# Output projections, gates and their sum laid out by feature, values copied tile by tile, and five pieces of work moved at the kernel's seams

### Which function is being tuned?

```python
# first block; h is the normed x, proj = h @ w_in split into dq, dk, dv, gates, ...
o_diff = causal_multimap_attention(dq, dk, dv, weights, scale)   # "diff", then norm and silu gate
o_mla = causal_multimap_attention(mq, mk, mv, ones, scale)       # "mla", then silu gate
merged = (sigmoid(g_diff) * (o_diff @ w_proj_diff)
          + sigmoid(g_mla) * (o_mla @ w_proj_mla))
x = x + merged @ w_out
...
# second block: z = rms_norm(x) @ w_in_first; dilated attention ("dil") on q, k, v of z,
# a recurrence over chunks on the other columns of z ("streams"), then a feed-forward part
```

### What was edited?

The gates ("g") and the proj products swap their operands: the weights become the stationary side and 512 tokens the moving side, so a tile holds 128 features and 512 tokens. The sum MG then has its features on the partitions already; ScalarE and VectorE split it straight from SBUF, and its 64 transposes go. The tiles of w_out wait for the first four blocks of the last column group, then for the last four, in place of one wait for all. The number of products stays.

At the seams: the k projection starts in bank 6 instead of bank 0; behind the last v tile three weight units are split instead of four; the values mV of mla are copied as each tile ends; no unit is split behind the last k2 half and behind the first two steps of dil; and the splits of the last stream move into the first step of the chunks.

```diff
+LAST_STREAM = ("z", "g", 1)
...
+        def pe_block_steps(pe, key, x, us, last, emptied):
+            b = bank[key] = allb.next()
+            wait_all(pe, free[b])
+            cols, tok = block_of(x)
+            for j, (u, wh, wl) in enumerate(us):
+                pe.wait_ge(*w_lo[u])
+                for k in range(2):
+                    e = j == 3 and k == 1
+                    pe.mm(Bk[b], wh[:, k, cols], AH[:, 2 * j + k, tok], j + k == 0, False)
+                    pe.mm(Bk[b], wh[:, k, cols], AL[:, 2 * j + k, tok], False, False)
+                    m = pe.mm(Bk[b], wl[:, k, cols], AH[:, 2 * j + k, tok], False, e)
...
+        def block_of(x):
+            return slice(128 * (x % 4), 128 * (x % 4) + 128), slice(512 * (x // 4), 512 * (x // 4) + 512)
...
-                W.pump((name, s), times=2 if beside else 1)
+                W.pump((name, s), times=2 if beside else 0 if name == "dil" and s < 2 else 1)
...
-        MG = R[:, 8192:16384].rearrange("p (t d) -> p t d", t=8)
+        MG = R[:, 8192:16384].rearrange("p (c s) -> p c s", c=8)
...
+        def sum_at(buf, c, x):
+            return buf[:, 4 * c + x % 4, block_of(x)[1]]
...
-            allb.ids, allb.i = list(range(8)), -1
+            allb.ids, allb.i = list(range(8)), 5
             free[6] = free[7] = [ms_sum["h", 7]]
             us = W.take4(pe, "k")
...
-                pe_tokens(pe, ("v", t), 512, t, us, [], t == 7, out_act["v", t])
+                pe_tokens(pe, ("v", t), 512, t, us, [], t == 7, out_act["v", t], units=3)
...
-                        yield from pe_tokens_steps(pe, key, 512, t, us, [], t == 7, out_act[key])
+                        yield from pe_block_steps(pe, key, t, us, t == 7, out_act[key])
...
-                        wait_all(pe, free[b] + [t_lo["o", 1, t, 0] if kind else t_lo["o0", t]])
-                        tok = slice(128 * t, 128 * t + 128)
+                        cols, tok = block_of(t)
+                        wait_all(pe, free[b] + [t_lo["o", 1, t // 4 * 4 + 3, 0] if kind else t_lo["o0", t // 4 * 4 + 3]])
...
-                                pe.mm(Bk[b], OH[kind][:, 2 * j + k, tok], wh[:, k, :], j + k == 0, False)
-                                pe.mm(Bk[b], OH[kind][:, 2 * j + k, tok], wl[:, k, :], False, False)
-                                m = pe.mm(Bk[b], OL[kind][:, 2 * j + k, tok], wh[:, k, :], False, j + k == 2)
+                                pe.mm(Bk[b], wh[:, k, cols], OH[kind][:, 2 * j + k, tok], j + k == 0, False)
+                                pe.mm(Bk[b], wh[:, k, cols], OL[kind][:, 2 * j + k, tok], False, False)
+                                m = pe.mm(Bk[b], wl[:, k, cols], OH[kind][:, 2 * j + k, tok], False, j + k == 2)
...
-                        elif kind and n >= 2:
-                            parts(("m", (n - 2) // 8, (n - 2) % 8), MG[:, (n - 2) % 8, 512 * ((n - 2) // 8):512 * ((n - 2) // 8) + 512], 4,
-                                  [merged[(n - 2) // 8, (n - 2) % 8]])
...
-            for t in (6, 7):
-                parts(("m", 1, t), MG[:, t, 512:1024], 4, [merged[1, t]])
-            wait_all(pe, [t_lo["m", 1, 7, 0]])
...
-                    pe_tokens(pe, ("out", c, t), 512, t, us, [], t == 7, out_dve["out", c, t], units=2 if c else 4)
+                    pe_tokens(pe, ("out", c, t), 512, t, us, [t_lo["m", 1, t // 4 * 4 + 3]], t == 7, out_dve["out", c, t], units=2 if c else 4)
...
-                    free[pe_half(pe, ("k2", c, s_), u, 128, s_, s_ == 1)] = [out_act["k2", c, s_]]
+                    free[pe_half(pe, ("k2", c, s_), u, 128, s_, s_ == 1, units=0 if c == 3 and s_ else 1)] = [out_act["k2", c, s_]]
...
-            act.wait_ge(*mm_done["mv", 7])
-            for t in range(8):
+            for t in range(8):
+                act.wait_ge(*mm_done["mv", t])
                 act.act(mV3[:, t, :], Bk[at("mv", t)], ACT.Copy).then_inc(*out_act("mv", t))
...
+            def first_part_m(c, x):
+                wait_all(act, [merged[c, x], mm_done["proj", 1, 1, x // 4 * 4 + 3] if c else mm_done["proj", 1, 0, 7]])
+                act.act(sum_at(AH, c, x), sum_at(MG, c, x), ACT.Copy).then_inc(*t_hi("m", c, x))
...
-                    W.hi(act, (*key, s_))
+                    if (*key, s_) != LAST_STREAM:
+                        W.hi(act, (*key, s_))
...
             def first(t):
                 z = t % 2
+                if t == 0:
+                    W.hi(act, LAST_STREAM)
                 yield
...
             def parts_m(n):
-                dve_parts(dve, ("m", n // 8, n % 8), 4, n % 8, lo=4 * (n // 8))
+                c, x = n // 8, n % 8
+                dve.wait_ge(*t_hi["m", c, x])
+                dve.tt(sum_at(AL, c, x), sum_at(MG, c, x), sum_at(AH, c, x).bitcast(F32), ALU.subtract).then_inc(*t_lo("m", c, x))
```

More of the change, by code:

```diff
@@ L573, in pe_tokens, with pe_half @@
             W.pump(key, times=units if last else 1)
-        def pe_half(pe, key, unit, m, s_, last, waits=(), amid=None):
+        def pe_block_steps(pe, key, x, us, last, emptied):
[9 more added lines that the diff above has]
+                    m = pe.mm(Bk[b], wl[:, k, cols], AH[:, 2 * j + k, tok], False, e)
+                    if e:
+                        m.then_inc(*mm_done(*key))
+                    elif last and k == 1:
+                        m.then_inc(*w_used(u))
+                if last:
+                    W.done(u, (mm_done, key) if j == 3 else (w_used, u))
+                if j == 3:
+                    free[b] = [emptied]
+                yield
+        def block_of(x):
+            return slice(128 * (x % 4), 128 * (x % 4) + 128), slice(512 * (x // 4), 512 * (x // 4) + 512)
+        def pe_half(pe, key, unit, m, s_, last, waits=(), amid=None, units=1):
             u, wh, wl = unit
@@ L590, in pe_half @@
                 W.done(u, (mm_done, key))
-            W.pump(key)
+            W.pump(key, times=units)
             return b
@@ L1080, in tensor @@
                     key = ("g", 1, kind, t)
-                    pe_tokens(pe, key, 512, t, us, [], t == 7, out_act[key], units=2 if kind else 4)
+                    for _ in pe_block_steps(pe, key, t, us, t == 7, out_act[key]):
+                        pass
+                    W.pump(key, times=(2 if kind else 4) if t == 7 else 1)
                     if kind == 0 and t < 2:
@@ L1787, in before_mla @@
             def before_mla(s):
-                for t in {16: range(3), 17: range(3, 8)}.get(s, ()):
+                for t in {16: range(4), 17: range(4, 8)}.get(s, ()):
                     split_o0(t)
+            def first_part_m(c, x):
+                wait_all(act, [merged[c, x], mm_done["proj", 1, 1, x // 4 * 4 + 3] if c else mm_done["proj", 1, 0, 7]])
+                act.act(sum_at(AH, c, x), sum_at(MG, c, x), ACT.Copy).then_inc(*t_hi("m", c, x))
             act_attention(act, "mla", before=before_mla)
@@ L1804, in scalar @@
                         elif kind and n >= 3:
-                            act_parts(act, ("m", (n - 3) // 8, (n - 3) % 8), 4, (n - 3) % 8, lo=4 * ((n - 3) // 8))
-            for t in (5, 6, 7):
-                act_parts(act, ("m", 1, t), 4, t, lo=4)
+                            first_part_m((n - 3) // 8, (n - 3) % 8)
+            for x in (5, 6, 7):
+                first_part_m(1, x)
             fa = 0
@@ L1819, in final_line @@
                 fa += 1
-            final_banks = [t_lo["m", 1, 7, 0]]
+            final_banks = [weighted[1, 1, 7]]
             for c in range(2):
@@ L2292, in vector @@
                         w = back_at[kind, c, t]
-                        dve.tt(w if kind else MG[:, t, 512 * c:512 * c + 512], Bk[at("proj", *key)], w, ALU.mult).then_inc(*weighted(*key))
+                        dve.tt(w if kind else sum_at(MG, c, t), Bk[at("proj", *key)], w, ALU.mult).then_inc(*weighted(*key))
                         n = 8 * c + t
@@ L2475, in stream @@
                 for s_ in range(2):
-                    W.lo(dve, (*key, s_))
+                    if (*key, s_) != LAST_STREAM:
+                        W.lo(dve, (*key, s_))
                     wait_all(dve, [z_out[(*key, s_)]] + list(waits))
@@ L2567, in first @@
                 yield
+                if t == 0:
+                    W.lo(dve, LAST_STREAM)
                 yield
@@ L2750, in gpsimd @@
                     wait_all(po, [weighted[c, 1, t], weighted[c, 0, t]])
-                    m = MG[:, t, 512 * c:512 * c + 512]
+                    m = sum_at(MG, c, t)
                     po.tt(m, m, back_at[1, c, t], ALU.add).then_inc(*merged(c, t))
@@ L2872, in sync @@
             get("norm_final", MASK, bass_rows(a["norm_final"].rearrange("(a n) -> a n", a=1), 128))
-            wait_all(sp, [tr_done["m", 1, 7, 0]])
+            wait_all(sp, [t_lo["m", 1, 7]])
             get("norm_mix_pre", g2row, row("norm_mix_pre_2"))
```

### What does the profiler show before the change?

One profiled execution on the slowest core, in us unless ns is written; L12 is line 12 of the kernel. 1 busy time (PEld: TensorE's weight loads), 2 busy tenths in 40 slices (PEclk: granted clock), 3 DMA queues, 4 the chain that ended last, 5 costly groups with the idle time before them and its releaser, 6 DMA issues.

```text
span 2442.0 us, 42112 instructions
## 1 busy us (share of the span) xinstructions
PE 2350.7 (96%) x18276; PEld 1915.8 (78%) x18276; DVE 1036.6 (42%) x1830; ACT 806.5 (33%) x1508; POOL 287.9 (12%) x313
## 2 busy tenths in 40 slices
PE   7999999999899999999999989989999999999998
PEld 5776778998767878886687878878788888888886
DVE  6324553121244425304545535665644343443434
ACT  4223542232433314314444334434521212212122
POOL 1200002120101110000000002221310101101013
PEclk9999999999999999999999989999999999999999
DMA  4110102022201443300121220004321111111103
GB/s 159 35 52 27 57 33 94 22 87 76 74 1 63 132 151 101 99 18 28 31 70 35 65 72 17 13 20 155 121 61 43 44 52 52 52 44 45 51 26 138
DMA packets 113787, 153.56 MB, mean 63 GB/s; under 512 B 14049, under 2 KB 74721, under 8 KB 113282
## 3 DMA queue, kind: packets, MB, share of 16 engines
q1 hardware_dynamic: 105826, 122.55, 16.1%
q0 software_dynamic: 7776, 28.32, 3.0%
HBM read 122.01 MB, written 28.84 MB: 62 GB/s over the span
## 4 chain that ended last, share of the span: by engine, by line
PE 87%; DVE 6%; ACT 3%; issue 2%; DMA 1%; POOL 0%; DVEq 0%; SPq 0%; ACTq 0%; POOLq 0%
PE PS L101 82%; PE PS L104 5%; DVE R L71 2%; DVE W L63 1%; DVE Wr L63 1%; DVE Ar L63 1%; ACT Wr L97 1%; ACT C L97 0%; DVE A L63 0%; ACT PS L98 0%; DVE R L63 0%; ACT A L97 0%; ACT R L97 0%; DVE C L85 0%; DMA RAWS<-w_in 0%
## 5 line engine op out<-in xcount | busy, mean ns | idle before, releaser
L101 PE MATMUL PS<-Wr,Ar 128*128 128x512 f32 (+2 forms) x3168 | 739.7, 390 | 6.9 <-ACT R L97 3.0
L101 PEld LDWEIGHTS PS<-Wr,Ar 128*128 128x128 f32 x3168 | 582.5, 190 | 129.4 <-ACT C L97 9.5
L101 PE MATMUL PS<-Ar,Wr 128*128 128x512 f32 (+1 forms) x2592 | 602.3, 393 | 1.7 <-DVE Ar L63 1.6
L101 PEld LDWEIGHTS PS<-Ar,Wr 128*128 128x128 f32 (+1 forms) x2592 | 487.9, 189 | 106.4 <-DVE Ar L63 2.2
L101 PE MATMUL PS<-Wr,Rr 128*128 128x512 f32 (+1 forms) x1848 | 419.2, 386 | 0.0
L101 PEld LDWEIGHTS PS<-Wr,Rr 128*128 128x128 f32 x1848 | 341.4, 188 | 68.7
L63 DVE TENSOR_TENSOR Wr<-RAWS,Wr 128x1024 fp32r<-128x1024 f32 (+2 forms) x155 | 186.5, 1210 | 391.8 <-ACT Wr L97 390.7
L97 ACT ACTIVATE Wr<-RAWS 128x1024 fp32r<-128x1024 f32 (+2 forms) x155 | 160.0, 1039 | 406.2 <-PE PS L101 362.1
L63 DVE TENSOR_TENSOR R<-PS,R 128x512 f32<-128x512 f32 x240 | 160.8, 689 | 133.0 <-PE PS L101 133.0
L97 ACT ACTIVATE R<-PS 128x512 f32<-128x512 f32 (+3 forms) x120 | 65.3, 554 | 367.9 <-PE PS L101 230.2
L101 PE MATMUL PS<-A 64*64 64x64 f32 (+2 forms) x4096 | 144.9, 232 | 13.3 <-ACT A L97 6.5
(11 more groups left out here) (143 smaller groups left out, 1971.6 us busy)
## 6 DMA issues: line engine op xcount, KB each, us to landing
RAWS<-w_in SPq DMA_DIRECT2D x35, 512.0 KB, 4.2
RAWS<-w_ffn_up SPq DMA_DIRECT2D x32, 512.0 KB, 4.1
RAWS<-w_ffn_down SPq DMA_DIRECT2D x32, 512.0 KB, 3.5
RAWS<-w_in_first SPq DMA_DIRECT2D x25, 512.0 KB, 3.8
weights_kept<-C POOLq DMA_DIRECT2D x32, 256.0 KB, 2.3
C<-weights_kept SPq DMA_DIRECT2D x32, 256.0 KB, 2.6
RAWS<-w_out SPq DMA_DIRECT2D x16, 512.0 KB, 3.9
x_kept<-R POOLq DMA_DIRECT2D x16, 512.0 KB, 3.0
```

The source lines that it names most:

```text
L101: return self.e.matmul(out, l, r, start=start, stop=stop) if self.e else self.none
```

### How long did it take before?

| | before |
|---|---|
| time, median of 3 runs (lowest to highest) | 2442.06 us (2438.28 to 2449.43) |
| the profiled execution: time, span | 2443.81 us, 2442.0 us |
| mean granted TensorE clock | 0.983 |
| TensorE busy (PE) / VectorE / ScalarE / GpSimd | 96% / 42% / 33% / 12% |
| chain that ended last | PE 87%, DVE 6%, ACT 3%, issue 2%, DMA 1% |
| all products and transposes by the chain | L101 82%, L104 5% |
| a weight split in front of the dil attention | ScalarE 0.96 us, VectorE 1.23 us |

### What was predicted before the run?

TensorE was taken as the bound, busy 96% of the span with 87% of the chain. Terms of 13, 3.7, 2.5, 3.4, about 3 and about 1 us summed to 26.6; less a little, 2417 us, range 2409 to 2426.

### What happened to the run time?

New time over old: 0.9908, so faster.

The changed kernel took 2421.64 us (median of 4 runs, 2414.96 to 2426.41) against 2443.57 us for the kernel before in the same comparison: ratio 0.9908, 95% interval 0.988 to 0.9936. The profiled execution has a span of 2420.3 us against 2442.0, and a granted TensorE clock of 0.988 against 0.983. TensorE is busy for 97% of the span and holds 88% of the chain; its transposes (L104) fell from 739 to 675, which are the 64 of the sum. Runs of one kernel are spread over some 10 us, so what each part of the change is worth is read from the traces, stretch by stretch.

What follows compares the result with a forecast made beforehand.

Steps and rivals of the forecast that it cites:

- main term: Merging stretch through w_out: 13 us saved, from 6.2 of transposes, 5.2 of waiting and 1.8 of slow restart.
- the seam in front of the dilated attention (dil): In front of dil: two splits, each 0.96 us on ScalarE alone, leave the chain, saving about 3 us.
- the last stream: Splits of the last stream, moved into the first step of the chunks: a gain of about 1 us.
- slow restart: First 37 products of w_out take 10.30 us against 8.5 at pace, read as restart after idling: 1.8 us.
- The k, diff and mla seams: TensorE waits before k, diff and mla: gains of 3.7, 2.5 and 3.4 us, the last from eight copies becoming one.
- The rival: No gain, near 2442 us, if group waits and moved splits open some 26 us of TensorE gaps; same 0.03, slower 0.02.

### Why was the prediction nearly right, and which term failed?

The prediction was 2417 us with a range of 2409 to 2426; 2421.64 us was measured. Direction, range and main term held. The forecast was 4.6 us too good. One term, the seam in front of the dilated attention (dil), had the wrong sign and missed by 7 us; three others (the diff and mla seams and the last stream) gave 3.7 us more in the traces than forecast, so it is partly luck that the total came out as near.

**The main cause: no more turning of the sum.** The prediction put it at 13 us: 6.2 us of transposes between products, 5.2 us of waiting for the last of the sum, 1.8 us of slow restart. It counted one quartet of transposes twice: 13 of the 16 stand between products, which makes 5.7 us, and three in the wait, as the timeline of before shows behind the last projection:

```profile
876.34 1.03 PE L104 MATMUL PS<-C,R 128*128 128x128 f32 x8
...
879.71 0.63 PE L104 MATMUL PS<-C,R 128*128 128x128 f32 x4 [2.34 <-POOL R L63]
```

So its sum is 12.7 us. Reading the 1.8 us as a slow restart was right: in the 10.30 us of the first 37 products of w_out the granted clock was 0.83 before, and 1.00 in the 32 us behind them. Measured: the stretch from the first projections into the second block fell from 215.60 to 202.32 us, 13.3 us, and with the sum by feature alone, the seams as before, it was 202.43 us and the kernel took 2432.09 us (ratio 0.9953, 0.9937 to 0.997). With the feature layout kept but every tile of w_out waiting for the whole sum, 8.7 us of the 13.3 came back: 5.30 us of idling and about 3 us of slow products after it, at a granted clock of 0.67. So the larger part of the gain, 7.0 us by the lines of before and 8.7 by this run, is not the transposes' own time but that half of the tokens' sum is complete while the last projections still run.

**The k, diff and mla seams.** These are the waits of TensorE in front of the k projection and of the first products of the diff and mla attentions. Predicted 3.7, 2.5 and 3.4 us; measured 3.4, 3.9 and 4.25 us, in stretches of the two profiled executions. The idle time taken from TensorE at diff and mla was read well (2.63 to 0.69 us, and eight copies of 4.03 us to one); what was sized too low is the pace of the first products after it. Behind the shorter gap at diff the first 12 weight products took 3.01 us, at a granted clock of 1.00, where they took 5.49 us before, at 0.50 (first line before, second after):

```profile
180.35 5.49 PE L101 MATMUL PS<-Wr,Ar 128*128 128x512 f32 x12
...
173.53 3.01 PE L101 MATMUL PS<-Ar,Wr 128*128 128x512 f32 x12
```

At mla the first eight products took 1.18 us instead of 2.00, again at 1.00 instead of 0.50. So a shorter gap paid twice, in idle time and in the clock behind it; 0.50 and 1.00 are the two levels, 1.2 and 2.4 GHz. With these seams put back and the sum by feature kept, the k and diff stretches returned to those of before within 0.3 us; in the four kernels that have the seams each of the two agrees to 0.2 us. The mla stretch was 487.4 us in two of these four and 489.0 in the other two, so its 4.25 us holds to 1.6 us.

**The dil seam, the step that failed.** The prediction said that in front of dil "two splits leave the chain" for a gain of about 3 us, and it took off "a little" for moved splits that delay attention steps. Measured: a loss of 4.3 us, so this term alone missed by 7 us. The prediction costed the engines' part of the split and overlooked where its weights come from. In this kernel the load of a unit is issued in the place that the split's position gives it; with the split moved to a later step, it fell behind two loads of 1.5 MB, landed 8.39 us after its issue, and ScalarE waited 4.83 us for it, with dil's copies behind the split in its program order; TensorE then idled 6.82 us. With the splits put back in front of dil the kernel took 2413.87 us. With the split left where it was moved to and only its load issued earlier it took 2413.47 us: the late load is the whole loss. And the 3 us were never there: with the load in time TensorE's gaps of 1.81 and 2.16 us at dil's start turn into gaps of 1.89 and 2.37 us two steps later, and the stretch is the same to 0.2 us. A split in dil's third and fourth step held TensorE up as much as one in front of its first steps; later steps were not tried.

The Trainium skill says on the page "DMA: Bandwidth & Descriptors", section "Issuing engines are not separate DMA queues", that DMAs started by different engines run on the same 16 DMA engines and interleave. Here one queue issued both, and the trace shows no interleaving: 1.47 MB of the rows moved before 1091 us, the load's packets, of 512 bytes to 2 KB, only after it. The load took 8.39 us, where the median load of the same weights took 4.5 us.

**The last stream.** Predicted about 1 us; 2.5 us in the profiled execution. In three other runs with the same code at this place the stretch was 17.63 us, 5.5 us under before, and with the sum by feature alone, where the splits stand as before, it was 23.13 us. The move takes ScalarE's 1.06 us and VectorE's 1.23 us from ahead of the last copies of the streams, on which TensorE's next products wait, and TensorE's idle time there falls from 3.30 to 1.66 us (first line before, second after):

```profile
1422.48 1.97 PE L101 MATMUL PS<-W,A 64*64 64x64 f32 x32 [3.30 <-DVE A L63]
...
1400.77 1.15 PE L101 MATMUL PS<-W,A 64*64 64x64 f32 x32 [1.66 <-DVE A L63]
```

So 1.6 us is the gap itself. Whether the clock then stays up differs from run to run: granted 0.60 before, 0.64 in the profiled execution of the change, 1.00 in the kernel with the dil seam undone, whose gap is the same 1.66 us. The prediction gave the split's own time and not what the clock makes of the gap.

**The rival.** The prediction named one way to end without a gain. New gaps of 26 us from the waits for groups of four blocks did not come: the 372 products of the last projections and w_out run without one. The moved splits did open a new gap, 6.82 us at dil, but in one place only.

### What carries over to other kernels?

Where the next product can be fed by an output with its features on the partitions, swapping the operands so that it comes out that way saves more than the transposes: the wait of the last tiles and the slow products behind it go too, if the consumer waits only for the part that it reads. A piece of work moved to a later place takes its load with it: before moving it, read what is issued ahead of that load in the queue, and which copies stand behind it in the engine's order. And look for work at the new place that covers it: here, moved from dil's start to its third and fourth step, it changed the stretch by 0.2 us once its load was in time.

### What did the hardware show that was not expected?

GpSimd's addition of the two kinds of projections became slower, though it did the same on the same shape: 1.29 us each before, 1.60 us on the mean after. Within one trace of the changed kernel both values stand side by side (the timeline of GpSimd and VectorE):

```profile
823.20 1.29 POOL L63 TENSOR_TENSOR R<-R,C 128x512 f32<-128x512 f32 x1 [1.43 <-DVE C L63]
...
825.75 0.68 DVE L63 TENSOR_TENSOR Ar<-R,Ar 128x512 fp32r<-128x512 f32 x1
825.91 1.66 POOL L63 TENSOR_TENSOR R<-R,C 128x512 f32<-128x512 f32 x1 [1.43 <-DVE C L63]
```

The addition takes 1.29 us alone and 1.66 us when VectorE's low part, which now reads the sum from SBUF and no longer from PSUM, runs beside it; before, beside a low part that read PSUM, it stayed at 1.29 us. The Trainium skill's page "GPSIMD Engine Reference", section "1. Specifications", lists contention with VectorE instructions that have two SBUF inputs; the trace agrees, and its price here is 0.37 us. In the changed kernel it lies off the chain.

The other surprise is the clock: the same code between the last stream tile and the chunks took 20.68 us in one profiled execution and 17.63 us in three others, and the streams, in which TensorE never idles, took 154.1 or 155.8 us without regard to the kernel. Differences of one to three microseconds between two single traces are therefore no evidence by themselves here.
